# Expert weights in 4 MB fills from the fourth job on, gate and up in runs of 32 KB per partition

## What was changed

The fourth to the fifteenth job take six fills of 4 MB, each into two neighbouring slots, issued when both slots are free: for gate and up two blocks h for each expert, for down one fill for each expert with both halves. The contraction of gate and up is split in blocks of 512 with four rows per partition, no longer 256 with two, so such a fill reads 32 KB in one run per partition; a 2 MB part of it reads 16 KB, as before. TensorE waits for both fills of a block (one of each expert) before its first matmul. The first three jobs and the last keep 2 MB fills (with some in quarters and halves), in the new order of slots. Four buffers become one so that neighbouring slots touch.

```diff
-        rowsT = sb("rowsT", [P, 4096])
-        kvx = sb("kvx", [P, 4096])
-        early = sb("early", [P, 4096])
-        work = sb("work", [P, 7936])
+        high = sb("high", [P, 4 * 4096 + 3840])
+        early, kvx, rowsT = (high[:, 4096 * i:4096 * i + 4096] for i in range(3))
+        work = high[:, 3 * 4096:3 * 4096 + 7936]
...
+        def two_slots(s):
+            return ring[:, s * SLOT:(s + 2) * SLOT] if s < OWN else high[:, (s - OWN) * SLOT:(s - OWN + 2) * SLOT]
...
-        gu_v = w_gate_up[0].rearrange("e (q p k) n -> e q p k n", p=P, k=2)
+        gu_v = w_gate_up[0].rearrange("e (q p k) n -> e q p k n", p=P, k=4)
         dn_v = w_down[0].rearrange("e (q p k) n -> e q p k n", p=P, k=4)
 
 
-        job_fills = [(a, "gu", q) for q in range(4) for a in range(2)] + \
-                    [(a, "dn", q) for q in range(2) for a in range(2)]
-
+        job_fills = [(a, "gu", 2 * h + r) for h in range(2) for a in range(2) for r in range(2)] + \
+                    [(a, "dn", q) for a in range(2) for q in range(2)]
+
+        def fill_of(kind, q, a):
+
+            return job_fills.index((a, kind, q))
...
+        SINGLE_JOBS = (0, 1, 2, PAIRS - 1, ROUNDS * PAIRS - 1)
+        singles = [JOB_FILLS * j + m for j in SINGLE_JOBS for m in range(JOB_FILLS)]
+
+        def singles_before(g):
+
+            return len([h for h in singles if h < g and h % RING == g % RING])
+
+        def doubles_before(i, p, m, late):
+
+            jobs = SINGLE_JOBS[:4] if late else SINGLE_JOBS[:3]
+            s = slot_of(p, m)
+            return fills_before(i, p, m) - len([1 for j in jobs for n in range(JOB_FILLS) if (JOB_FILLS * j + n) % RING == s])
...
+            def quarter(g, n):
+
+                j, m = divmod(g, JOB_FILLS)
+                s = g % RING
+                if n == 3:
+                    released(j, m)
                 else:
+                    sp.wait_ge(s_rel, n + 1)
+                if job_fills[m][1] == "gu":
+                    src = weights(j, m, n // 2, n // 2 + 1, slice(D * (n % 2), D * (n % 2) + D))
                 else:
+                    src = weights(j, m, n, n + 1)
+                sp.dma_start(slot(s)[:, D * n:D * n + D], src.rearrange("p k n -> p (k n)")).then_inc(
+                    landed[s] if n == 3 else s_part[g], 16)
...
+            def last_job(j):
+
+                for q in range(3):
+                    for a in range(2):
+                        single(j, fill_of("gu", q, a))
+                for n in range(2):
+                    for a in range(2):
+                        last_half(j, fill_of("gu", 3, a), n, s_quarter)
+                for q in range(2):
+                    for n in range(2):
+                        for a in range(2):
+                            last_half(j, fill_of("dn", q, a), n, s_half[q])
+
+            def job(i, p, pair, late=False):
+
+                for d in range(JOB_FILLS // 2):
+                    m, a = 2 * d, d % 2
+                    s = slot_of(p, m)
+                    for n in (m, m + 1):
+                        sp.wait_ge(spent[s + n - m], fills_before(i, p, n))
+                    e = 2 * pair + a
+                    if d < 4:
+                        src = gu_v[e, d // 2, :, :, :].rearrange("p k n -> p (k n)") if isinstance(e, int) else \
+                            gu_v[bass.ds(e, 1), d // 2, :, :, :].rearrange("e p k n -> p (e k n)")
+                        dst = two_slots(s)
+                    else:
+                        src = dn_v[e, :, :, :, :].rearrange("q p k n -> p q (k n)") if isinstance(e, int) else \
+                            dn_v[bass.ds(e, 1), :, :, :, :].rearrange("e q p k n -> p (e q) (k n)")
+                        dst = two_slots(s).rearrange("p (q n) -> p q n", q=2)
+                    sp.dma_start(dst, src).then_inc(doubled[s // 2], 16)
...
+            for n in range(4):
+                quarter(10, n)
+                quarter(12, n)
+            for q, gs in ((1, (11, 13)), (2, (14, 16))):
+                for n in range(2):
+                    for g in gs:
+                        half(g, n, q)
+            used = [JOB_FILLS * j + fill_of(kind, q, a) for j in range(3) for kind, nq in (("gu", 4), ("dn", 2))
+                    for q in range(nq) for a in range(2)]
+            for g in used:
+                if 17 <= g + RING + 2 and g + RING < 3 * JOB_FILLS and g + RING not in s_part:
+                    single(*divmod(g + RING, JOB_FILLS))
+            for p in range(3, CYCLE):
                 job(0, p, p)
             with sp.Fori(1, PAIRS // CYCLE) as i:
                 for p in range(CYCLE):
                     job(i, p, CYCLE * i + p)
-            job(PAIRS // CYCLE, 0, PAIRS - 1, last=True)
+            last_job(PAIRS - 1)
...
-                d = hn[:, tb, :].rearrange("p (q k d) -> p q k d", q=4, k=2)
-                s = xs[:, tb, :].rearrange("p (q d k) -> p q k d", q=4, k=2)
+                d = hn[:, tb, :].rearrange("p (q k d) -> p q k d", q=2, k=4)
+                s = xs[:, tb, :].rearrange("p (q d k) -> p q k d", q=2, k=4)
...
+            def both_landed(i, p, m, late):
+
+                pe.wait_ge(doubled[slot_of(p, m) // 2], 16 * (doubles_before(i, p, m, late) + 1))
...
+                        if single:
+                            parts(i, p, ms)
+                            for m in ms:
+                                landing(i, p, m)
+                        elif q % 2 == 0:
+                            for m in ms:
+                                both_landed(i, p, m, late)
...
+                    ms = [fill_of("dn", q, a) for a in range(2)]
                     halves = split is not None
-                    if first and q == 1:
-                        pe.wait_ge(s_rows, 16 * 6)
                     if halves:
                         pe.wait_ge(s_half[q], 32 * split)
-                        w = [slot(slot_of(p, m)).rearrange("p (k n) -> p k n", k=4) for m in ms]
-                    else:
-                        w = tiles(i, p, ms, 4)
+                    elif single:
+                        parts(i, p, ms)
+                        for m in ms:
+                            landing(i, p, m)
+                    elif q == 0:
+                        for m in ms:
+                            both_landed(i, p, m, late)
+                    w = tiles(p, ms, 4)
...
+            job(0, 0, first=True, single=True)
+            job(0, 1, single=True)
+            job(0, 2, single=True)
             jobs(0, PAIRS // CYCLE - 1)
-            for p in range(1, CYCLE):
+            for p in range(3, CYCLE):
                 job(PAIRS // CYCLE - 1, p)
             pe.wait_ge(s_flag, 1)
```

More of the change, by code:

```diff
@@ L228, in layer_kernel @@
         s_bias, s_half = sem("expert_biases_loaded"), [sem(f"last_halves_landed{q}") for q in range(2)]
-        s_rel, s_rows = sem("first_job_rows_read"), sem("first_down_rows_landed")
-        s_early = [sem(f"second_job_halves_landed{q}") for q in range(2)]
+        s_rel = sem("first_job_rows_read")
+        s_part = {g: sem(f"parts_of_fill_{g}_landed") for g in (10, 12, 11, 13, 14, 16)}
+        doubled = [sem(f"double_landed{i}") for i in range(RING // 2)]
         s_out = sem("stored")
@@ L443, in pre_fill, with weights @@
                 sp.dma_start(slot(f % PRE).rearrange("p (k n) -> p k n", k=KD), pre_fills[f]).then_inc(landed[f % PRE], 16)
-            def expert_fill(i, p, m, pair, fresh=False):
+            def weights(j, m, r0, r1, cols=slice(None)):
                 a, kind, q = job_fills[m]
-                s = slot_of(p, m)
-                if not fresh:
[L450 to L454, removed]
-                else:
-                    src = view[bass.ds(e, 1), q, :, :, :].rearrange("e p k n -> p (e k) n")
-                sp.dma_start(slot(s).rearrange("p (k n) -> p k n", k=nk), src).then_inc(landed[s], 16)
@@ L459, in half_quarter @@
[L459 to L471, removed]
-                else:
-                    sp.wait_ge(s_rel, k + 1)
-                sp.dma_start(slot(s).rearrange("p (k n) -> p k n", k=4)[:, k, :],
-                             dn_v[m % 2, 1, :, k, :]).then_inc(landed[s] if k == 3 else s_rows, 16)
@@ L477, in early_half @@
[L477 to L481, removed]
-                else:
[L483 to L506, removed]
+                e = 2 * (j % PAIRS) + a
@@ new lines, in weights, with released, single @@
+                if kind == "gu":
+                    return gu_v[e, q // 2, :, 2 * (q % 2) + r0:2 * (q % 2) + r1, cols]
+                return dn_v[e, q, :, r0:r1, cols]
+            def released(j, m):
+                i, p = divmod(j, CYCLE)
+                sp.wait_ge(spent[slot_of(p, m)], fills_before(i, p, m))
+            def single(j, m, fresh=False):
+                k = 2 if job_fills[m][1] == "gu" else 4
+                s = slot_of(j % CYCLE, m)
+                if not fresh:
+                    released(j, m)
```

(110 more changed lines are left out.)

## The computation

```python
def moe_ffn(h, w_router, b_router, w_gate_up, b_gate_up, w_down, b_down):
    ...
    logits = (ht @ w_router).astype(jnp.float32) + b_router.astype(jnp.float32)
    top_val, top_idx = lax.top_k(logits, TOP_K)
    top_w = jax.nn.softmax(top_val, axis=-1)
    combine = jnp.sum(jax.nn.one_hot(top_idx, N_EXPERTS, dtype=jnp.float32) * top_w[..., None], axis=1)
    ...
    for e in range(N_EXPERTS):
        gu = ht @ w_gate_up[e] + b_gate_up[e]
        gate = jnp.minimum(gu[:, :D_EXPERT], SWIGLU_LIMIT)
        up = jnp.clip(gu[:, D_EXPERT:], -SWIGLU_LIMIT, SWIGLU_LIMIT)
        act = (up + 1.0) * (gate * jax.nn.sigmoid(SWIGLU_ALPHA * gate))
        y = y + combine[:, e:e + 1] * (act @ w_down[e] + b_down[e])
    return y.reshape(B, T, D)
```

## Where the time went without the edit

| | |
|---|---|
| time, median of 3 runs | 1282.23 us (1281.88 to 1282.59) |
| the profiled execution | 1282.27 us, span 1280.6 us |
| TensorE busy | 1213.1 us, 95% of the span |
| VectorE, ScalarE busy | 344.4 us (27%), 158.1 us (12%) |
| moved by DMA | 445.74 MB in 58396 packets, mean 348 GB/s |
| transfer rate in slices 14 to 38 of 40 | 426 to 429 GB/s |
| fills of 2 MB in the ring, issue to landing | 36.7 us (gate and up), 36.4 us (down) |
| TensorE waiting for gate and up fills | 18.2 + 9.0 + 9.0 us |
| TensorE waiting for down fills | 5.1 + 1.5 + 1.5 us |

### One profiled run, no edit

The page is one execution under the profiler, slowest core; times in us unless marked ns, Lnnn a source line. Parts: engine busy times, 40 slices in busy tenths (PEclk is TensorE's granted clock), DMA queues, the critical chain, the costliest instruction groups (busy, mean ns, idle before and its releaser), DMA issues.

```text
span 1280.6 us, 13865 instructions
## 1 busy us (share of the span) xinstructions
PE 1213.1 (95%) x5738; PEld 591.6 (46%) x5738; DVE 344.4 (27%) x669; ACT 158.1 (12%) x296; POOL 41.9 (3%) x73
## 2 busy tenths in 40 slices
PE   8999999999999999999999999899999989999988
PEld 7687896468444343343333334343423333343422
DVE  2747653402232113121130312020211303031202
ACT  3353320014111000010000000000100000000001
POOL 4100220000000000000000000000000000000000
PEclk9999999999999999999999999999999999999999
DMA  8634410382889999999999999999999999999995
GB/s 256 230 119 140 137 67 1 95 311 102 358 336 427 429 426 428 428 426 429 427 426 427 428 427 428 428 426 428 429 426 427 429 426 429 427 427 429 427 420 236
DMA packets 58396, 445.74 MB, mean 348 GB/s; under 512 B 12664, under 2 KB 12696, under 8 KB 32600
## 3 DMA queue, kind: packets, MB, share of 16 engines
q1 hardware_dynamic: 55288, 444.69, 84.1%
q10 hardware_dynamic: 3040, 0.08, 0.1%
HBM read 443.69 MB, written 1.07 MB: 347 GB/s over the span
## 4 chain that ended last, share of the span: by engine, by line
PE 62%; DMA 33%; SPq 2%; DVE 1%; issue 1%; ACT 1%; POOL 0%; DVEq 0%; POOLq 0%; ACTq 0%
DMA ring<-in_w_down_dram 21%; PE ps L2089 17%; PE ps L2040 11%; PE ps L1472 9%; DMA kvx<-in_w_down_dram 6%; DMA work<-in_w_down_dram 6%; PE ps L1977 4%; PE ps L1479 4%; PE ps L1706 2%; PE ps L1779 2%; SPq L493 2%; PE ps L1984 1%; PE ps L1560 1%; PE ps L2052 1%; PE ps L1677 1%
## 5 line engine op out<-in xcount | busy, mean ns | idle before, releaser
L2040 PE MATMUL ps<-ring,work 128*64 128x512 f32 x1248 | 279.0, 601 | 18.4 <-DMA ring<-in_w_gate_up_dram 18.2
L2040 PEld LDWEIGHTS ps<-ring,work 128*64 128x64 f32 x1248 | 92.4, 138 | 201.1 <-issue 194.7
L1389 DVE TENSOR_TENSOR xs<-xs,ps 128x512 f32<-128x512 f32 x64 | 44.0, 688 | 400.2 <-PE ps L1984 400.2
L2089 PE MATMUL ps<-ring,work 128*64 128x512 f32 x608 | 136.8, 597 | 6.7 <-DMA ring<-in_w_down_dram 5.1
L2040 PE MATMUL ps<-early,work 128*64 128x512 f32 x208 | 95.1, 612 | 9.0 <-DMA kvx<-in_w_gate_up_dram 9.0
L2040 PE MATMUL ps<-kvx,work 128*64 128x512 f32 x208 | 95.2, 613 | 0.0
L2040 PE MATMUL ps<-rowsT,work 128*64 128x512 f32 x192 | 86.4, 604 | 9.0 <-DMA work<-in_w_gate_up_dram 9.0
L938 ACT ACTIVATE work<-ps 128x512 f32<-128x512 f32 x32 | 19.1, 597 | 569.6 <-DVE ps L1402 569.6
L1472 PE MATMUL ps<-rowsT,ring 128*128 128x256 f32 x384 | 84.4, 380 | 3.2 <-DVE rowsT L1006 3.2
L2040 PE MATMUL ps<-work 128*64 128x512 f32 x192 | 86.6, 605 | 0.0
L2089 PEld LDWEIGHTS ps<-ring,work 128*64 128x64 f32 x608 | 42.6, 137 | 81.3 <-issue 73.6
(11 more groups left out here) (314 smaller groups left out, 1208.9 us busy)
## 6 DMA issues: line engine op xcount, KB each, us to landing
ring<-in_w_gate_up_dram SPq DMA_DIRECT2D x74, 2048.0 KB, 36.7
ring<-in_w_down_dram SPq DMA_DIRECT2D x34, 2048.0 KB, 36.4
early<-in_w_gate_up_dram SPq DMA_DIRECT2D x12, 2048.0 KB, 35.4
kvx<-in_w_gate_up_dram SPq DMA_DIRECT2D x12, 2048.0 KB, 39.7
rowsT<-in_w_gate_up_dram SPq DMA_DIRECT2D x12, 2048.0 KB, 35.4
work<-in_w_gate_up_dram SPq DMA_DIRECT2D x12, 2048.0 KB, 39.7
ring<-in_w_in_dram SPq DMA_DIRECT2D x7, 2048.0 KB, 9.9
work<-in_w_down_dram SPq DMA_DIRECT2D x6, 2048.0 KB, 38.5
```

Source lines behind the costliest of these rows:

```text
L1389: V.tensor_tensor(dst, dst, ps[banks[tb]][:, :], ALU.add).then_inc(j_add, 1)
L2040: ins = M.matmul(ps[b][r, :], hgT[:, k, r], w[a][:, kk, WIDE * b:WIDE * b + WIDE], start=False, stop=(k == KD - 1))
L2089: ins = M.matmul(ps[4 + b][r, :], actT[:, k, r], w[a][:, kk, WIDE * b:WIDE * b + WIDE], start=False, stop=(k == KF - 1))
```

## A guess before measuring

The prediction took the weight stream to bound the kernel from the fourth job on and TensorE the tail. A loss of 4.3 us at the end less 5 us of stream gain made -0.7 us: 1281.5 us, between 1277.5 and 1287 us.

## Measured

Slower: a run takes 0.53% more time than it did.

| | before | after |
|---|---|---|
| median | 1281.88 us (1281.02 to 1282.59, 5 runs) | 1288.29 us (1287.18 to 1289.34, 5 runs) |
| ratio, 95% interval | | 1.0053 (1.0040 to 1.0066) |
| profiled execution, span | 1280.6 us | 1287.7 us |
| DMA packets | 58396 | 50844 |
| TensorE busy | 1213.1 us | 1220.2 us |

The change costs 6.4 us. The first view is the end of the chain that ended last, kernel after (start us, us, what); it answers to the earlier trace rows.

The account below looks back on a forecast made before the run.

Parts of the forecast that it names:

- The stream bounds the middle: From the fourth job on, the weight stream sets the time: 58.73 us of transfers per job, TensorE busy for 53.60 us.
- the start would hold: At the first 4 MB fills: no delay, as fills landed at least 15.5 us after issue and doubles issue only 7 to 11 later.
- The stream gains 5 us: Jobs four to fifteen: fewer packets and completions cut transfer time by 4 to 6 us, taken as 5.
- a price of 0.083 us for each set of packets saved: Each 4 MB gate and up fill saves one set of packets and completions; four per job save 0.33 us.
- the halved completions of the down fills: The two down fills per job keep their packets and save at most 0.17 us more.
- The end gives back 4.3 us: Job fifteen's down phase waits for all 8 MB, so TensorE bounds the tail: last down matmul at 1278.0 us, against 1273.7.
- The strongest way to the slower side: 32 KB packets move no faster than 16 KB; only the lost overlap at the end remains: 1286.5 us; slower by over 0.2%: 0.30.
- The range: Whole kernel: between 1277.5 and 1287 us, around an expected 1281.5 us.

## Afterwards

### Why the prediction was wrong

The main cause of the measured +6.4 us: with 4 MB fills TensorE gets its weights in coarser steps, falls further behind the stream, and near the end has no time to make that good, so the last 76.3 us are TensorE's and no longer the stream's. A wait of the fifteenth job for all four of its down fills, put into the kernel before with nothing else changed, took it from 1281.93 to 1293.57 us, 11.6 us more; less the 4.8 us by which the weights land earlier in the changed kernel, that is 6.8 us. The changed kernel with its thirteenth to fifteenth job put back to 2 MB fills, which the last has already, took 1279.05 us.

**The stream bounds the middle: right.** TensorE waited about 5 us per job before and, in fewer pieces, after. What these waits cost in the middle does not show in the time: nine jobs with 4 MB fills, followed by four with 2 MB, gave a kernel faster than before. That the start would hold was right too: TensorE's first wait for a 4 MB fill came at 557 us and was 0.88 us long.

**The stream gains 5 us: the size right, by luck.** The fifteenth job's weights had all landed at 1204.4 us, and at 1209.2 us in the kernel before with the one longer wait. The prediction had a price of 0.083 us for each set of packets saved, from the rate of 421 GB/s that it read in the last job between 1220 and 1235 us, as that of 1 MB halves. Up to 1230 us, though, the stream there was still moving 2 MB fills, at 418 GB/s; this is the DMA view of 1220 to 1230 us in the kernel before, with packets of 16 KB beside the completions:

```profile
DMA packets 287, 4.18 MB, mean 418 GB/s; under 512 B 30, under 2 KB 30, under 8 KB 30
```

So the difference from 428 GB/s does not price a packet. The runs make the price some 0.10 us, 5.0 us over 48 gate and up fills of 4 MB. And the sum gave a part of this to the halved completions of the down fills. With the down fills alone put back to 2 MB the rate stayed at 430 GB/s, and with 4 MB fills of 16 KB runs it fell to 427 GB/s and the weights landed at 1209.4 us. So the gain is that of the longer runs: the two landings are 5.0 us apart, over 57243 - 50844 = 6399 packets on 16 engines, an estimate of 12.5 ns for each packet spared on an engine. The page "DMA: Bandwidth & Descriptors" of the Trainium skill says, under "Anatomy of one DMA" (it describes transfers issued by GpSimd, these are SyncE's), that the write of the semaphore at the end of a transfer is itself almost free on trn2; the unchanged 430 GB/s with twice as many down fills agrees.

**The end gives back 4.3 us: the mechanism right, the size too small.** This is the step that failed. The later start of the fifteenth job's down phase does make TensorE set the end, but the prediction let the last job follow without a break and counted all matmuls at full clock. It took 18.7 us for the rest of the fifteenth job and 49.8 us for the last, with the 0.1 us of the landing 68.6 us; it was 76.3 us. So from a landing at 1209.4 us the end would come at 1285.7 us, 12.0 us after the 1273.7 of the kernel before and not 4.3. The 7.7 us that were missing, from the chain of the changed kernel:

| piece | counted | measured | more |
|---|---|---|---|
| first 8 down matmuls (16 records) after the wait | 3.65 | 6.13 | 2.5 |
| nothing to do ahead of the last job | 0 | 3.00 | 3.0 |
| first 32 gate and up matmuls (64 records) of the last job | 13.88 | 15.58 | 1.7 |
| from the last gate and up matmul to down | 2.4 | 3.0 | 0.5 |

The second row was to be seen in the trace of the kernel before. There, too, TensorE stood for 3.04 us where the code branches on the overflow flag ahead of the last job, but it then still waited 0.99 us for weights:

```profile
1221.45 1.14 PE L1927 MATMUL ps<-masks,pairsel 32*128 32x512 f32 x8 [3.04 <-issue]
...
1230.60 1.94 PE L2040 MATMUL ps<-ring,work 128*64 128x512 f32 x8 [0.99 <-DMA ring<-in_w_gate_up_dram]
```

The prediction built its TensorE time for the last job from an earlier job, which has no such branch. That the branch makes the gap is read from the code; no run moved it. A gap that is hidden behind the stream turns into time once TensorE sets the end.

The first and third rows are the granted clock. It was 0.59 of full speed for the 6.2 us after the wait of the fifteenth job (half, 1.2 of 2.4 GHz, for most of it) and 0.79 for 8.2 us after the gap. With matmuls put into that wait it stayed at 1.00, and the first 8 down matmuls took 3.58 us. The waits before the change were at most 2.7 us; after it they were up to 5.2 us, and the middle shows the same: of ten waits ahead of down, from 617 to 1146 us, the six of 3.2 to 5.2 us were each followed by 0.51 to 0.76 (mean of the next 6 us); of the four of 2.4 to 2.7 us one was followed by 0.53 and three by 1.00. The page "TensorE: Matmul & The Clock Gate" of the Trainium skill, in its Part 1, has the same two levels and lets idle time lower the clock; this trace agrees with both.

**What the experiments' own misses add.** That one job put back would be enough was wrong: with the fifteenth job alone put back to 2 MB fills the kernel took 1284.46 us. Each job makes good only about 5 us of the lag, the difference of 58.7 us of stream and 53.6 us of TensorE, and the coarser wait adds up to 10 us to it, an estimate from the 9.8 us that a pair of 2 MB fills takes, twice 4.9 us. That the gate and up blocks would do no harm at the end was wrong as well: with down in 2 MB fills in every job the kernel still took 1283.83 us, and TensorE's last wait was for such a block, 91 us before the last scatter.

**The range** reached to 1287 us, and the median of 1288.29 us lies above it. The strongest way to the slower side was given as 1286.5 us, for a stream with no gain at all. With that gain really gone, by 16 KB runs, the kernel took 1292.92 us. That is 6.4 us above the 1286.5: the range was too narrow because the end was underestimated.

### What to carry to other kernels

When a stream of transfers sets the time, a larger transfer has two prices: it lands later as a whole, and the consumer's lag behind the stream grows by it. Both are free as long as the consumer has time to catch up, so large transfers belong in the middle and small ones in as many jobs at the end as the catching up takes. Here some 10 us of lag at 5 us per job; one job put back gave 1284.46 us and three gave 1279.05, two were not run. And once a change lets the other engine set the end, that stretch has to be summed from its own rows, hidden gaps and slower clock included, not from a job in the middle.

### What the runs showed of the hardware

- Runs of 32 KB in place of 16 KB raised a full stream from 427 to 430 GB/s; half as many completions with the same runs raised it not at all (427 GB/s).
- The same gap of some 3 us ahead of the last job was followed by full clock in some profiled runs (after 3.04 us before, 2.66 us with the one longer wait in the kernel before, 2.77 us with the fifteenth job put back) and by some us at half clock in others (after 3.00 us in the changed kernel, 2.78 us with 16 KB runs, 3.12 us with the extra matmuls). What decides it is not settled here. Nor is the spread: with the fifteenth job, the down fills or the last four jobs in 2 MB fills the runs lay 3.6 to 4.8 us apart, in the other kernels 1.5 to 2.7 us.
- A float32 matmul of 128 rows, 128 columns and 512 elements took 0.86 us at full clock (eight in 6.87 us). The matmuls on 64 columns each, one for each expert, start together in pairs in the traces (two at 523.21 us in the kernel before), and took 0.46 us per matmul (8 matmuls, 16 records, in 3.65 us).
